# A hybrid decoder block on 8 cores: who issues the window copies of the convolution, where its forward transforms stand, and who scales its rows

### What is the reference?

```python
u = rms_norm(h, norm_mix_g[l])
q, k, v, r, a_lr, c_in, g_gla, g_conf = jnp.split(u @ w_in[l], pts, axis=-1)
log_a = jax.nn.log_sigmoid(a_lr @ w_alpha_up[l] + b_alpha[l]) / GATE_TAU
o = gla_chunked(qh, kh, vh, ah)                    # gated linear attention, 4 heads
o = rms_norm(o, gla_norm_g[l]) * jax.nn.silu(r)
br_gla = o @ w_gla_o[l]

c1, c2 = jnp.split(c_in, 2, axis=-1)
c = c1 * jax.nn.sigmoid(c2)
c = causal_dwconv(c, conf_dw_w[l], conf_dw_b[l])   # 31 taps, one filter a channel
c = layer_norm(c, conf_ln_g[l], conf_ln_b[l])
br_conf = jax.nn.silu(c) @ w_conf_o[l]

merged = jax.nn.sigmoid(g_gla) * br_gla + jax.nn.sigmoid(g_conf) * br_conf
h = h + merged @ w_out[l]
a, bv = jnp.split(rms_norm(h, norm_ffn_g[l]) @ w_up[l], 2, axis=-1)
h = h + (jax.nn.silu(causal_dwconv(a, ffn_dw_w[l], ffn_dw_b[l])) * bv) @ w_down[l]
```

### What does the change do?

The window copies are issued by ScalarE's queue, right after its `c2` activations, and no longer by SyncE's behind the load of piece `('r', 1)`. Every F stands one stage earlier on TensorE, except the fourth, which stands behind the third attention output; I follows it. `vector_window_norm` is gone, and GpSimd does the same `tensor_scalar` after the window's rstd. VectorE's and GpSimd's orders follow.

```diff
         def tensor_full(pe, n):
...
-            for nm in ('k', 'q'):
...
+            tensor_channels(pe, n, 'k')
+            tensor_forward(pe, n, 0)
+            tensor_channels(pe, n, 'q')
             tensor_scores(pe, n, 0)
-            tensor_forward(pe, n, 0)
+            tensor_forward(pe, n, 1)
+            tensor_inverse(pe, n, 0)
             tensor_rows(pe, n, [('r', 0)], lambda b: ('r', n, 0, b), all_blocks(n), rows_u)
             tensor_scores(pe, n, 1)
-            tensor_forward(pe, n, 1)
-            tensor_inverse(pe, n, 0)
+            tensor_forward(pe, n, 2)
+            tensor_inverse(pe, n, 1)
             tensor_rows(pe, n, [('r', 1)], lambda b: ('r', n, 1, b), all_blocks(n), rows_u)
             tensor_out(pe, n, 0)
-            tensor_forward(pe, n, 2)
-            tensor_inverse(pe, n, 1)
             tensor_chunks(pe, n, 'gg', 0, U)
             tensor_out(pe, n, 1)
             tensor_scores(pe, n, 2)
-            tensor_forward(pe, n, 3)
             tensor_inverse(pe, n, 2)
             tensor_chunks(pe, n, 'gg', 1, U)
             tensor_out(pe, n, 2)
+            tensor_forward(pe, n, 3)
+            tensor_chunks(pe, n, 'gc', 0, U)
             tensor_inverse(pe, n, 3)
-            tensor_chunks(pe, n, 'gc', 0, U)
...
         def scalar_full(act, n):        # after the c2 activations
+            load_windows(act, n)
             scalar_kT(act, n, 0)
...
         def vector_full(dve, n):
+            vector_kq(dve, n, 'k')
+            vector_spectrum(dve, n, 0)
             vector_kq(dve, n, 'q')
             vector_mask(dve, n, 0)
-            vector_spectrum(dve, n, 0)
-            vector_mask(dve, n, 1)
             vector_spectrum(dve, n, 1)
             vector_window_stats(dve, n, 0)
+            vector_mask(dve, n, 1)
+            vector_spectrum(dve, n, 2)
+            vector_window_stats(dve, n, 1)
             vector_state(dve, n, 0)
-            vector_spectrum(dve, n, 2)
             vector_heads(dve, n, 0)
-            vector_window_norm(dve, n, 0)
-            vector_window_stats(dve, n, 1)
             vector_state(dve, n, 1)
             vector_mask(dve, n, 2)
-            vector_spectrum(dve, n, 3)
             vector_heads(dve, n, 1)
-            vector_window_norm(dve, n, 1)
             vector_window_stats(dve, n, 2)
             vector_state(dve, n, 2)
...
             vector_heads(dve, n, 2)
+            vector_spectrum(dve, n, 3)
             vector_window_stats(dve, n, 3)
-            vector_window_norm(dve, n, 2)
-            vector_window_norm(dve, n, 3)
...
         def pool_window(pool, n, w):
...
+            pool.tensor_scalar(YN[0:m, w, :], y32[0:m, w % 2, :], mv[0:m, w, 0:1], rstd['c'][0:m, w:w + 1],
+                               ALU.subtract, ALU.mult)._wait_ge(*r_set.at(('c', n, w))).then_inc(*yn_l.inc((n, w)))
...
-                for b in range(3):
-                    pool_heads(pool, n, b)
-                    pool_window(pool, n, b)
+                pool_window(pool, n, 0)
+                pool_window(pool, n, 1)
+                pool_heads(pool, n, 0)
+                pool_heads(pool, n, 1)
+                pool_window(pool, n, 2)
+                pool_heads(pool, n, 2)
                 pool_window(pool, n, 3)
...
         def sync_program(sp):
...
-                if name == ('r', 1):
-                    load_windows(sp, n)
```

More of the change, by code:

```diff
@@ L631, in tensor_conv_transposes, with tensor_channels @@
                 t.then_inc(*ps.fill(key))
+        def tensor_channels(pe, n, nm):
+            i, w = weights(pe, n, (nm,))
+            for h in range(4):
+                tensor_columns(pe, (nm, n, h), w, h, U, 0, tokens(n))
+            release[i] = (nm, n, 3)
         def tensor_full(pe, n):
@@ L1219, in mv_last @@
             return mv_l.at((n, w - 1)) if w else mv_l.at((n - 1, windows(n - 1) - 1))
[L1221 to L1229, removed]
         def vector_full(dve, n):
@@ L1262, in vector_full @@
                 for h in range(4):
-                    dve.wait_ge(*t32_at(n, 0, h))
+                    dve.wait_ge(*t32_at(n, 2, h))
                 dve.tensor_copy(elp[:, :], eb[:, :, TT - 1]).then_inc(*elp_l.inc(n))
             vector_heads(dve, n, 2)
+            vector_spectrum(dve, n, 3)
             vector_window_stats(dve, n, 3)
-            vector_window_norm(dve, n, 2)
-            vector_window_norm(dve, n, 3)
             for m in range(8):
@@ L1343, in pool_window @@
             pool.wait_ge(*mv_l.at((n, w)))
-            pool_rstd(pool, 'c', ('c', n, w), w, 1, LN_EPS, 1, valid(n, w))
+            m = valid(n, w)
+            pool_rstd(pool, 'c', ('c', n, w), w, 1, LN_EPS, 1, m)
+            if n > NP:
+                pool.wait_ge(*ps.filled(('ub', n - 1, NFC - 1)))
+                pool.wait_ge(*u2k_l.at(n - 1))
+            for g in range(2):
+                pool.wait_ge(*bn_l.at((n, w, g)))
+            pool.tensor_scalar(YN[0:m, w, :], y32[0:m, w % 2, :], mv[0:m, w, 0:1], rstd['c'][0:m, w:w + 1],
+                               ALU.subtract, ALU.mult)._wait_ge(*r_set.at(('c', n, w))).then_inc(*yn_l.inc((n, w)))
         def pool_program(pool):
@@ L1451, in segments, with load_windows @@
             return out
-        def load_windows(sp, n):
+        def load_windows(act, n):
             for w in range(windows(n)):
@@ L1456, in load_windows @@
                 if n > NP and w < windows(n - 1):
-                    sp.wait_ge(*ps.filled(('F', n - 1, w, 1)))
+                    act.wait_ge(*ps.filled(('F', n - 1, w, 1)))
                 elif n == NP:
-                    sp.wait_ge(*ps.filled(('S', 3)))
+                    act.wait_ge(*ps.filled(('S', 3)))
                 for g in range(2):
                     for b in range(3):
-                        sp.wait_ge(*ps.drained(('c1', n, g, b)))
+                        act.wait_ge(*ps.drained(('c1', n, g, b)))
                 for j, (row, b, at, count) in enumerate(segs):
-                    sp.dma_start(out=win[row:row + count, w, :], in_=ct[at:at + count, b, :]).then_inc(
+                    act.dma_start(out=win[row:row + count, w, :], in_=ct[at:at + count, b, :]).then_inc(
                         *win_in[w].inc((n, w) if j == len(segs) - 1 else (n, w, j)))
```

### What does the profiler show before the change?

How to read it: one execution, slowest core, us unless ns; L and a number is a source line. 1 busy time by engine, 2 the same in 40 slices (tenths; PEclk the granted TensorE clock), 3 DMA queues, 4 the chain that set the end, 5 groups by cost and what they waited for, 6 DMA issues and landing times.

```text
span 3148.6 us, 41695 instructions; the slowest of 8 cores (3141.4 to 3148.6 us)
## 1 busy us (share of the span) xinstructions
PE 2538.0 (81%) x14822; PEld 1389.8 (44%) x14822; DVE 1339.2 (43%) x2358; ACT 1140.3 (36%) x2363; POOL 249.4 (8%) x400
## 2 busy tenths in 40 slices
PE   0001266699989989989989989999899899899888
PEld 0000133345655445455455455455455455455454
DVE  1000155444455355355355355345445445444544
ACT  0002255545345144145154154153253253253332
POOL 2000000002011010020020020020020020020010
PEclk9998588899999999999999999999999999999999
DMA  9999911244855645735735635735645635635544
GB/s 136 120 118 124 115 61 61 75 156 150 290 165 188 225 143 188 234 134 196 231 129 186 235 130 190 236 134 192 216 147 192 211 141 199 209 146 195 181 160 148
DMA packets 81119, 526.11 MB, mean 167 GB/s; under 512 B 8895, under 2 KB 9326, under 8 KB 30393
## 3 DMA queue, kind: packets, MB, share of 16 engines
q1 hardware_dynamic: 78345, 484.86, 45.0%
q0 software_dynamic: 2576, 38.59, 10.9%
HBM read 534.18 MB, written 55.05 MB: 187 GB/s over the span
## 4 chain that ended last, share of the span: by engine, by line
PE 60%; another core or an unknown queue 11%; DVE 9%; ACT 8%; DMA 5%; issue 4%; POOL 2%; SPq 0%; DVEq 0%; ACTq 0%; POOLq 0%
PE ps L164 58%; DMA win<-ct 4%; ACT junk L170 3%; ACT SC L170 2%; ACT a_e L170 2%; PE ps L167 2%; DMA y<-H 2%; DVE H L188 2%; DVE Z L182 1%; DVE HN L188 1%; POOL XN L179 1%; DVE a_B L185 1%; DVE HN L179 1%; DVE T L188 1%
## 5 line engine op out<-in xcount | busy, mean ns | idle before, releaser
L164 PE MATMUL ps<-YU,slot 128*128 128x384 bf16 (+3 forms) x3872 | 619.3, 321 | 0.0
L164 PEld LDWEIGHTS ps<-YU,slot 128*128 128x128 bf16 x3872 | 376.5, 97 | 242.0 <-issue 0.3
L164 PE MATMUL ps<-slot,U 128*128 128x512 bf16 (+1 forms) x2112 | 479.6, 387 | 0.5 <-ACT win L170 0.5
L164 PE MATMUL ps<-U,slot 128*128 128x384 bf16 (+1 forms) x2272 | 403.1, 339 | 49.4 <-DVE HN L188 45.6
L188 DVE SCALAR_TENSOR_TENSOR a_e<-ps,vec,a_e 128x384 f32<-128x384 f32 (+1 forms) x484 | 293.1, 606 | 268.8 <-ACT a_e L170 260.3
L164 PE MATMUL ps<-slot,shared 128*128 128x512 bf16 (+1 forms) x1552 | 340.9, 379 | 0.2 <-POOL shared L182 0.2
L170 ACT ACTIVATE junk<-H 128x1024 bf16<-128x1024 f32 x130 | 137.6, 1058 | 530.1 <-DVE H L182 273.2
L164 PEld LDWEIGHTS ps<-U,slot 128*128 128x128 bf16 x2272 | 230.4, 102 | 218.9 <-issue 92.4
L164 PEld LDWEIGHTS ps<-slot,U 128*128 128x128 bf16 (+1 forms) x2112 | 208.6, 100 | 262.4 <-issue 29.1
L170 ACT ACTIVATE a_e<-ps,vec 128x384 f32<-128x384 f32 (+1 forms) x242 | 160.1, 662 | 341.8 <-PE ps L164 340.7
L164 PEld LDWEIGHTS ps<-slot,shared 128*128 128x128 bf16 (+1 forms) x1552 | 150.7, 98 | 183.6 <-issue 5.1
(11 more groups left out here) (132 smaller groups left out, 2645.0 us busy)
## 6 DMA issues: line engine op xcount, KB each, us to landing
slot<-wsc SPq DMA_DIRECT2D x386, 1024.0 KB, 5.0
wsc<-weights POOLq DMA_DIRECT2D x35, 1024.0 KB, 189.2
slot<-wsc SPq DMA_DIRECT2D x22, 768.0 KB, 4.3
H<-xp SPq DMA_DIRECT2D x10, 1536.0 KB, 7.1
H<-xf SPq DMA_DIRECT2D x10, 1536.0 KB, 9.1
y<-H SPq DMA_DIRECT2D x10, 1536.0 KB, 7.1
win<-ct SPq DMA_DIRECT2D x10, 240.0 KB, 14.3
win<-ct SPq DMA_DIRECT2D x10, 196.0 KB
```

What stands on the lines that cost most here:

```text
L164: return Step(self, self.engine and self.engine.matmul(*a, **k))
```

### What were the times without the change?

| what | value |
| --- | --- |
| profiled execution, its time | 3150.14 us |
| its span (core 7 of 3141.4 to 3148.6) | 3148.6 us |
| TensorE matmul / weight load busy | 81% / 44% |
| VectorE / ScalarE / GpSimd busy | 43% / 36% / 8% |
| DMA, mean | 167 GB/s |
| granted TensorE clock, all cores | 0.947 to 0.950 |
| F matmuls waited for the window copies | 32.6 us in 9 waits |
| matmuls of the gates (`ps<-U,slot`), idle before, for VectorE's `HN` | 45.6 us |
| last write of `ct` in the tile shown below | starts at 2010.58, takes 0.69 us |
| issue of one window copy on SyncE's queue | 828 ns, median |
| window copies of all tiles, issue to landing | 8.1 / 12.2 / 17.0 us (min, median, max) |

### Did it help?

The edit cost 0.66% of the run time.

The changed kernel takes 3178.18 us (median of 4) against 3154.95 us before: ratio 1.0066, 95% interval 1.0044 to 1.0087: slower, by little but clear of the noise. The profiled execution took 3171.17 us, with a span of 3169.6 us on its slowest core; before it was 3150.14 and 3148.6 us.

What follows compares the result with a forecast made beforehand. TensorE was taken to bound the kernel: 15 us a tile of waits and slow matmuls before, against 2 + 2.5 + 1 + 3.5 and 1 after, saves 5 us, over eleven tiles 55 us, giving 3098 us (3065 to 3135).

Steps and rivals of the forecast that it cites:

- GpSimd's scaling, about 1.1 us by the XN rows: On GpSimd, the fourth window's moved row scaling stands ahead of XN, priced from XN's 3.31 us for three.
- 3.5 us of wait for XN a tile: On TensorE, the next tile's transposes wait about 3.5 us for XN, behind the fourth window's later statistics and scaling.
- The other half of the step: The fourth window's inverse stands behind gc 0, so its statistics end some 3 us later, ahead of XN.
- 4 to 7 us to landing: Window copies on ScalarE's idle queue start at once and land in 4 to 7 us.
- 2 us of wait stay: TensorE's wait for window copies falls from 2.94 to 2 us; the first transform is wanted about 5 us behind c1's matmuls.
- The strongest way to a slower kernel: Copies still take the 12.2 us median; first transform waits some 8 us; with later XN about 3165 us; slower: 0.08.
- shrink from 3.50 and 4.62 us to nothing, 2.5 and 1 us: TensorE's first HN wait goes, the second shrinks to about 2.5 us, a new one inside gc 0 costs about 1 us.
- slow matmuls fall from 4 to 1 us a tile: Slower TensorE matmuls following its waits, counted at 4 us a tile before and 1 us after.
- the sum: Per tile, 15 us of waits and slow matmuls before, against 2 + 2.5 + 1 + 3.5 and 1 after: 5 us saved.

### Why was the prediction wrong?

The prediction was 3098 us, 55 us faster; the kernel became 0.66% slower (ratio 1.0066), some 21 us. The change had three parts: ScalarE's queue and no longer SyncE's issues the copies that fill the windows of the convolution, the windows' transforms stand elsewhere on TensorE, and GpSimd and no longer VectorE scales the convolution's rows.

**The main cause** is the row scaling of the conv windows that the change moved to GpSimd. It takes 3.78 us a window there, against 0.8 us on VectorE, and stands in GpSimd's in-order program ahead of the next tile's normalised rows XN and ahead of `sr_o`, which the attention heads need. In the changed kernel TensorE waited 47.1 us for XN in all, against 5.3 us before. With only this scaling put back on VectorE, XN's wait fell to 19.1 us and the changed kernel took 0.9945 of the time before (0.9926 to 0.9965) in place of 1.0066; with only this scaling moved, the kernel before took 1.0125. Both ways it is worth about 1.2%, some 39 us, more than the whole measured loss of 0.66%.

**Step: "GpSimd's scaling, about 1.1 us by the XN rows" for each window. Wrong, and the costliest.** The price was read from XN's row, an instruction with one per-row operand and the constant 1.0. The moved one has two, the window's mean and rstd. The elements, types and engine were alike, but the form was not: 3.78 us against 1.12 us once it was written as XN's is (times rstd, times 1.0, without the mean; operand and operation changed together, so which of them makes the length stays open). I forecast 3.5 us of wait for XN a tile; in the tile shown it was 5.26. With the scaling at 1.12 us, as it had been priced, the changed kernel took 0.9933 of the time before (0.9915 to 0.9951), 21 us faster: this one price makes some 42 of the 76 us between forecast and result. The other half of the step, the fourth window's inverse and statistics standing later, was right: with the scaling on VectorE the XN transposes still waited 19.1 us in all, 13.8 more than before the change.

**Step: the window copies take "4 to 7 us to landing" on ScalarE's queue, "so that 2 us of wait stay" a tile. Wrong in size.** All window copies together took 11.8 us to landing at the median (4.8 to 19.6), hardly less than the 12.2 us on SyncE's queue, where none had landed in under 8.1 us; window 0, which is wanted first, was used 10.6 us after its issue in one tile, and only where it went out ahead of the x load after 4.5 us. TensorE waited for them 58.6 us in all, 5.3 us a tile over eleven tiles, and 32.6 us before. Even with the scaling at 1.12 us it waited 51.3 us for them, where the forecast had 22; by these waits, this and the slow matmuls below are what is left of the 76 us. The new order asks for window 0 after 5.4 us, behind k's matmuls alone, and the old one after 11.6 us, behind those of q and the first scores too. At that moment the store of the last tile, the x load and weight loads fill the DMA engines (93.4% in the first 4 us by SyncE's queue alone), so that another queue gives an earlier issue but no free engine. With only the queue changed and the transforms left in their old places, the kernel took 0.9864 of the time before. With store and x load moved out of that stretch, the wait fell to 33.0 us and the kernel to 0.9991. The strongest way to a slower kernel named this case, copies as slow as before together with a later XN, with 3165 us; I gave being slower a chance of 0.08. That was too low: the scaling's price rested on a row of another form, and the 4 to 7 us lay below every landing time of the kernel before.

**Step: TensorE's waits for HN, the attention output scaled by VectorE, shrink from 3.50 and 4.62 us to nothing, 2.5 and 1 us. Right for the most part.** The first went and the others were 2.60 and 0.89 us. The last was forecast as new, but 0.49 us of it stood there before, as did 0.59 us for XN; the sum left both out of its side before. A wait of 1.09 us ahead of the second attention output was not foreseen: `sr_o` stood behind window 1's 3.78 us on GpSimd, and with the scaling on VectorE that wait was gone.

**Step: slow matmuls fall from 4 to 1 us a tile. Wrong.** They follow stretches in which TensorE idles, and the change moved those stretches, it did not remove them. The table of stretches after (start:end length, busy time of TensorE and of its weight loads, of VectorE, ScalarE and GpSimd, then granted clock, DMA share, GB/s):

```profile
2095.00:2101.00 6.00, 1.04 (x6) 0.34 (x4) 0.00 (x0) 0.49 (x1) 5.73 (x6) 0.96 0.54 178
2101.00:2104.00 3.00, 2.70 (x24) 2.56 (x25) 0.00 (x0) 2.08 (x5) 0.15 (x1) 0.51 0.00 0
```

After 6 us with 1.04 us of work the granted clock is 0.51, the lower of its two levels (1.2 of 2.4 GHz), and XN's last 22 transposes take 2.51 us where they took 1.39 us before. The 32 gate matmuls behind the longest HN wait take 7.04 us where 32 such took 5.36 elsewhere, and behind the wait for the copies two and four transforms take 1.01 and 1.91 us, against 0.59 and 1.03 for the next window. These three alone are 4.1 us in this tile, as much as the forecast had for all slow matmuls before. The Trainium skill, page "TensorE: Matmul & The Clock Gate", section "Part 1: The HAM clock gate", says that a gate halves the clock to 1.2 GHz once TensorE has been idle; by the two rows of the table the trace agrees.

**The sum.** By single runs from the kernel before: the queue alone (0.9864) about -43 us, the scaling alone (1.0125) about +39 us. The new order of the transforms was run only with the queue's change in it: 0.9945 with both against 0.9864 with the queue alone, so the order costs 15 us by the profiled spans (3125.9 against 3110.6 us) and some 25 by the ratios. The three make +11 to +21 us, where 21 were measured. Between the kernel with the queue alone and the one with both the HN waits fell by 53.0 us, those for copies rose by 41.6 and for XN by 13.8: the order gives back all that it wins. What it costs beyond that net of 2.4 us these runs don't split.

### What carries over to other kernels?

Price a moved instruction by a row of the same engine and the same form, operation and per-row operands included, and not by one of the same size; where no such row exists, bound it from both sides before summing. A transfer put on another engine's queue starts sooner but shares the DMA engines: look at what is posted in the stretch just before it, and ask for its result no sooner than that stretch allows. And when a wait is removed by moving work later on a chain, follow that chain to its next consumer, as here from the fourth window to XN.

### What did the runs show of the hardware?

- GpSimd's tensor_scalar on 98x1024, f32 to bf16: 3.78 us with mean and rstd as per-row operands (subtract, multiply), 1.12 us with rstd and the constant 1.0 (multiply, multiply). VectorE took 0.79 us for the first.
- A window copy issued while SyncE's queue held a store, an x load and weight loads showed no packet for 3.3 us, and its data was used 10.6 us after issue; issued 0.8 us ahead of the x load it was in use after 4.5 us.
- A late GpSimd result cost TensorE more than the wait: with only the row scaling moved to GpSimd, 26.9 us more of waiting for XN came with 16.8 us of slower transposes and matmuls behind them.
